# Turning the residual's last quarter on VectorE and through DRAM, in a two-layer transformer trunk

### What does this kernel compute?

```python
hn = rms_norm(h, ln_ffn_pre[i])
...
def swiglu(h, w_gate, w_up, w_down):
    return (jax.nn.silu(h @ w_gate) * (h @ w_up)) @ w_down
```

### What does the change do?

In the four crossings TensorE no longer transposes the last quarter. VectorE turns it from `h` in 32 by 32 blocks into `BQ`, ScalarE's queue writes `BQ` (512 KB) to a DRAM scratch tensor and reads it back in four transfers into `XQ`, which places the blocks; then ScalarE and VectorE make the high and low parts from `XQ` instead of PSUM.

```diff
+        BQ, XQ = zt("BQ", 32768, [P, 4, NT, 4, 32]), zt("XQ", 36864, [P, 4, NT, 4, 32])
...
             def fresh_in(q, quarter, ready):
 
 
+                if q in TURNS and quarter == 3:
+                    return
...
                 for j in range(first, 4):
-                    split(s, j)
-                    split_in(X, 2, TQ[name], 0, col, 2 * j, 4)
+                    if j == 3 and name in TURNED:
+                        k = TURNED.index(name)
+                        act.wait_ge(bq_ok, k + 1)
+                        act.dma_start(turned, BQ[:, :, :, :, :].rearrange("p q m c i -> p q (m c i)"))\
+                            .then_inc(bq_out, 16)
+                        split(s, j)
+                        act.wait_ge(bq_out, 16 * k + 16)
+                        for q in range(4):
+                            act.dma_start(XQ[32 * q:32 * q + 32, :, :, :, :].rearrange("p a m c i -> p a (m c i)"),
+                                          turned[:, q, :].rearrange("(a j) e -> j a e", a=4)).then_inc(xq_in, 16)
+                        act.wait_ge(xq_in, 64 * k + 64)
+                        for c in range(4):
+                            last = A(X[:, 12 + c, :].rearrange("p (m a i) -> p m a i", m=2, a=4),
+                                     XQ[:, :, :, c, :].rearrange("p a m i -> p m a i"), ACT.Copy,
+                                     scale=1.0 if col is None else vcol[:, col + 12 + c:col + 13 + c])
+                            if c % 2:
+                                last.then_inc(tx_hi, 1)
+                    else:
+                        split(s, j)
+                        split_in(X, 2, name, 0, col, 2 * j, 4)
                     after(j)
...
                 for j in range(4):
                     if between is None or j:
                         split(s, j)
-                    split_in(X, 2, TQ[name], 0, col, 2 * j, 4)
+                    if j == 3 and name in TURNED:
+                        for b in (6, 7):
+                            v.wait_ge(tx_hi, TQ[name] + b + 1)
+                            for c in (2 * b - 12, 2 * b - 11):
+                                for m in range(NT):
+                                    hi, lo = (t[:, 12 + c, m * P:m * P + P].rearrange("p (a i) -> p a i", a=4)
+                                              for t in X)
+                                    src = XQ[:, :, m, c, :]
...
+            def turn_quarter(k):
+
+                v.wait_ge(upd, 10 * k + 10)
+                for m in range(NT):
+                    last = V.transpose(BQ[:, :, m, :, :].rearrange("p q c i -> p c q i"),
+                                       h[:, m, 1536:D].rearrange("p (c q i) -> p c q i", c=4, q=4))
+                last.then_inc(bq_ok, 1)
...
+                def fresh_quarters(j):
+                    if j < 2:
+                        update(j + 2)
+                    if j == 1:
+                        turn_quarter(2 * layer)
...
                     if j == 1:
                         weigh(3)
                         update(3)
+                        turn_quarter(2 * layer + 1)
...
+    tensors["turned"] = nc.dram_tensor("turned", (P, 4, 256), F32, kind="Internal").ap()
```

More of the change, by code:

```diff
@@ L56 @@
 W_VG = (512 + W_GT) // 2
-TQ = {}
-_n = 0
+TURNED = ("ffn0", "ple0", "ffn1", "ple1")
+TQ, TP = {}, {}
+_n = _t = 0
 for _name, _k in (("mix0", 8), ("cqkv", 4), ("gla", 4), ("p0", 1), ("ffn0", 8), ("hid0", 22), ("ple0", 8),
                   ("mix1", 8), ("p1", 1), ("ffn1", 8), ("hid1", 22), ("ple1", 8)):
-    TQ[_name] = _n
+    TQ[_name], TP[_name] = _n, _t
     _n += _k
+    _t += 6 if _name in TURNED else _k
+TURNS = tuple(TQ[name] for name in TURNED)
 POW = ["mix0", "cqkv", "gla", "post0", "ffn0", "fpost0", "mix1", "post1", "ffn1", "fpost1"]
@@ L217, in build @@
     tok = lambda a: a.rearrange("(m p) d -> p m d", p=P)
+    turned = T["turned"]
     x_d, out_d = tok(T["x"][0]), tok(T["out"][0])
@@ L367, in build @@
         qe_ok, qt_ps, qt_sb = sem("qe_ok"), sem("qt_ps"), sem("qt_sb")
+        bq_ok, bq_out, xq_in = sem("bq_ok"), sem("bq_out"), sem("xq_in")
         cs_ps, cs_in, cs_e, cs_ok, cp_ps, pct_sb = (sem(n) for n in (
@@ L1133, in split, with split_in @@
                 A(wh[:, place % 2, 0:w], raw[:, place, 0:w], ACT.Copy).then_inc(hi_ready, 1)
-            def split_in(X, n, q, c0, col=None, b0=0, banks=2, bank0=0):
+            def split_in(X, n, name, c0, col=None, b0=0, banks=2, bank0=0):
                 for b in range(b0, b0 + n):
-                    act.wait_ge(tx_ps, q + (b + 1))
+                    act.wait_ge(tx_ps, TP[name] + (b + 1))
                     src = MB[:, bank0 + b % banks, :]
@@ L1275, in at_gap @@
                 if k == (QG, 2):
-                    split_in(XBh, 4, TQ["cqkv"], 0, 64, banks=4)
+                    split_in(XBh, 4, "cqkv", 0, 64, banks=4)
                 if k == (QG, 3):
@@ L1291, in at_gap @@
                 if k == (OUT0, 2):
-                    split_in(XBh, 4, TQ["gla"], 8, banks=4)
+                    split_in(XBh, 4, "gla", 8, banks=4)
                 if k in PP_AT:
-                    split_in(PXh, 1, TQ[f"p{PP_AT[k]}"], 0, bank0=3 * PP_AT[k])
+                    split_in(PXh, 1, f"p{PP_AT[k]}", 0, bank0=3 * PP_AT[k])
                 if k in KT_AT:
@@ L1353, in _ @@
             act.wait_ge(vt_sb, 1)
-            split_in(XAh, 1, TQ["mix0"], 0, 0, 0, 4)
+            split_in(XAh, 1, "mix0", 0, 0, 0, 4)
             act.wait_ge(raw_in[0], 16)
             A(wh[:, 0, 0:2 * W_ZC], raw[:, 0, 0:2 * W_ZC], ACT.Copy).then_inc(hi_first, 1)
-            split_in(XAh, 1, TQ["mix0"], 0, 0, 1, 4)
+            split_in(XAh, 1, "mix0", 0, 0, 1, 4)
             A(wh[:, 0, 2 * W_ZC:4 * W_ZC], raw[:, 0, 2 * W_ZC:4 * W_ZC], ACT.Copy).then_inc(hi_ready, 1)
@@ L1426, in _ @@
                     b = ffn_base(layer, g)
-                    q0 = TQ[f"hid{layer}"] + 2 * sum(GROUPS[:g])
+                    q0 = TP[f"hid{layer}"] + 2 * sum(GROUPS[:g])
                     def gate_tanh(s):
@@ L1541, in turned_in @@
                     for b in (2 * i, 2 * i + 1):
-                        act.wait_ge(tx_ps, TQ["mix1"] + b + 1)
+                        act.wait_ge(tx_ps, TP["mix1"] + b + 1)
                         for c in (2 * b, 2 * b + 1):
@@ L1554, in _ @@
                     if i == 3:
-                        split_in(XIN[1][0], 2, TQ["mix1"], 0, 32, 6, 4)
+                        split_in(XIN[1][0], 2, "mix1", 0, 32, 6, 4)
                     last = square_panel(i)
@@ L1614, in fresh_slot @@
                         split(s, j)
-                    split_in(X, 2, TQ[name], 0, col, 2 * j, 4)
+                    if j == 3 and name in TURNED:
[6 more added lines that the diff above has]
+                                    src = XQ[:, :, m, c, :]
+                                    if col is None:
+                                        last = V.tensor_tensor(lo, src, hi.bitcast(F32), ALU.subtract)
+                                    else:
+                                        last = V.scalar_tensor_tensor(lo, src, vcol[:, col + 12 + c:col + 13 + c],
+                                                                      hi.bitcast(F32), ALU.mult, ALU.subtract)
+                            last.then_inc(tx_lo, 1)
+                    else:
+                        split_in(X, 2, TQ[name], 0, col, 2 * j, 4)
                     if between is not None:
@@ L2103, in _ @@
                 update(1)
-                fresh_slot(f0, XIN[layer], f"ffn{layer}", 16 + 32 * layer, lambda j: update(j + 2) if j < 2 else None)
+                fresh_slot(f0, XIN[layer], f"ffn{layer}", 16 + 32 * layer, fresh_quarters)
                 U.loop(f0)
```

### Where does the old version spend its time?

One profiled execution on the slowest core, in us unless ns is written; L12 is line 12 of the kernel. 1 busy time (PEld: TensorE's weight loads), 2 busy tenths in 40 slices (PEclk: granted clock), 3 DMA queues, 4 the chain that ended last, 5 costly groups with the idle time before them and its releaser, 6 DMA issues.

```text
span 2399.4 us, 29798 instructions
## 1 busy us (share of the span) xinstructions
PE 2391.4 (100%) x11627; PEld 2002.5 (83%) x11627; DVE 1533.5 (64%) x1667; ACT 1048.5 (44%) x1006; POOL 20.5 (1%) x38
## 2 busy tenths in 40 slices
PE   9999999999999999999999999999999999999999
PEld 9988888888888888888888888888888888888887
DVE  5655656765466645668877777566764667457675
ACT  5455345443334334345544455453433434334453
POOL 1000100000000000000000000000000000000000
PEclk9999999999999999999999999999999999999999
DMA  8554556555665555556556633466556655565564
GB/s 263 179 170 142 180 181 214 191 196 193 193 194 194 193 194 192 172 184 224 193 183 204 198 109 116 150 228 193 192 180 205 193 192 193 193 193 184 184 211 140
DMA packets 227148, 449.10 MB, mean 187 GB/s; under 512 B 7994, under 2 KB 19522, under 8 KB 225764
## 3 DMA queue, kind: packets, MB, share of 16 engines
q1 hardware_dynamic: 225396, 440.76, 55.8%
q10 hardware_dynamic: 1648, 6.89, 0.8%
HBM read 445.51 MB, written 2.10 MB: 187 GB/s over the span
## 4 chain that ended last, share of the span: by engine, by line
PE 99%; DVE 0%; DMA 0%; ACT 0%; issue 0%; SPq 0%; ACTq 0%
PE PG L566 91%; PE MB L566 1%; PE MB L713 1%; PE MB L944 1%; PE MB L693 1%; PE MB L727 0%; PE PG L635 0%; PE PG L629 0%; PE PG L628 0%; PE MB L1097 0%; PE MB L691 0%; PE MB L695 0%; DMA raw<-in_ab_w_in 0%; PE MB L657 0%; PE MB L670 0%; PE MB L547 0%
## 5 line engine op out<-in xcount | busy, mean ns | idle before, releaser
L1584 DVE TENSOR_TENSOR whl<-raw,whl 128x2048 fp32r<-128x2048 f32 (+4 forms) x435 | 955.7, 2198 | 662.9 <-ACT whl L1133 639.5
L1133 ACT ACTIVATE whl<-raw 128x2048 fp32r<-128x2048 f32 (+4 forms) x434 | 799.4, 1843 | 1044.0 <-PE PG L566 957.0
L566 PE MATMUL PG<-whl,XBh 128*128 128x512 f32 (+1 forms) x3360 | 792.6, 386 | 0.0
L566 PE MATMUL PG<-whl,XAh 128*128 128x512 f32 (+1 forms) x3136 | 740.2, 386 | 0.6 <-ACT whl L1358 0.6
L566 PEld LDWEIGHTS PG<-whl,XBh 128*128 128x128 f32 x3360 | 622.8, 188 | 125.5 <-issue 0.2
L566 PEld LDWEIGHTS PG<-whl,XAh 128*128 128x128 f32 x3136 | 583.7, 188 | 117.5 <-issue 2.3
L566 PE MATMUL PG<-whl,XBl 128*128 128x512 f32 (+1 forms) x1680 | 411.2, 386 | 0.0
L566 PE MATMUL PG<-whl,XAl 128*128 128x512 f32 (+1 forms) x1568 | 383.9, 386 | 0.0
L566 PEld LDWEIGHTS PG<-whl,XBl 128*128 128x128 f32 x1680 | 311.0, 188 | 62.2
L566 PEld LDWEIGHTS PG<-whl,XAl 128*128 128x128 f32 x1568 | 291.5, 188 | 56.8
L2168 DVE STREAM_TRANSPOSE HT<-Hb 32x256 f32<-32x256 f32 x352 | 153.4, 436 | 5.6
(11 more groups left out here) (365 smaller groups left out, 1032.2 us busy)
## 6 DMA issues: line engine op xcount, KB each, us to landing
raw<-in_ffn_w_gate SPq DMA_DIRECT2D x88, 1024.0 KB, 5.1
raw<-in_ffn_w_up SPq DMA_DIRECT2D x88, 1024.0 KB, 5.2
raw<-in_ffn_w_down SPq DMA_DIRECT2D x64, 1024.0 KB, 5.0
raw<-in_nsa_w_in SPq DMA_DIRECT2D x36, 1024.0 KB, 5.0
raw<-in_ple_w_gate SPq DMA_DIRECT2D x32, 1024.0 KB, 5.0
raw<-in_ab_w_in SPq DMA_DIRECT2D x24, 1024.0 KB, 5.3
raw<-in_ffn_w_down SPq DMA_DIRECT2D x32, 768.0 KB, 4.3
raw<-in_ab_w_out SPq DMA_DIRECT2D x16, 1024.0 KB, 5.1
```

The costliest lines, as they stand in the source:

```text
L566: return mm(bank(m), X[x][:, chunk, m * P:(m + 1) * P], w[:, k, c * ncol:(c + 1) * ncol], start=x == 0 and w is wh and c == 0 and pos in ( ...
L1133: A(wh[:, place % 2, 0:w], raw[:, place, 0:w], ACT.Copy).then_inc(hi_ready, 1)
L1584: V.tensor_tensor(wl[:, k, 0:w], raw[:, place, 0:w], wh[:, k, 0:w].bitcast(F32), ALU.subtract).then_inc(lo_ready, 1)
```

### How long did it take before?

| | us |
|---|---|
| median of 3 runs | 2401.37 (2401.33 to 2401.71) |
| span of the profiled execution | 2399.4 |
| TensorE busy | 2391.4 (100%) |
| VectorE busy | 1533.5 (64%) |
| ScalarE busy | 1048.5 (44%) |
| share of TensorE in the chain that ended last | 99% |
| main load queue, share of the 16 DMA engines | 55.8% |
| granted TensorE clock | full speed in every slice |

### Did it help?

Slower: a run takes 1.3% more time than it did.

The changed kernel took 2432.67 us (median of 4 runs, 2432.05 to 2435.47) against 2401.35 us before: 31.3 us more, a ratio of 1.0132 with a 95% interval of 1.0121 to 1.0144. It is slower, and by more than the range allowed. That interval is about 3 us wide to either side.

The account below looks back on a forecast made before the run. The prediction took TensorE to set the time. Net of the transposes' gain and the waits, plus 1.5 us per FFN crossing and 2.5 per gate crossing made about 8 us: 2409 us, range 2400 to 2423.

Parts of the forecast that it names:

- The gain: Four crossings: taking out the last quarter's eight transposes gives TensorE back 0.8 to 0.9 us each, 3.2 to 3.6 in all.
- The third unit was to wait for VectorE: Each crossing: the turns delay the third quarter's low half to near 377.8 us, so TensorE's third unit waits 0.9 us.
- The pair of turns: VectorE, behind the update ending at 372.4 us: two 128x512 block turns, put at 1.7 us by free size.
- The direction and the place of the wait: Kernel slower (chance 0.67); TensorE's last unit waits 1 to 2 us for the returning quarter in the first FFN crossing.
- the price of the reads: Quarter's return from DRAM in four transfers: 3.6 us, perhaps 1 us more, there near 382 us in the first FFN crossing.
- 1 us for issue and pieces: Reads of the last quarter: perhaps 1 us extra for issue and for 1 KB pieces beside the weight stream.
- The write, priced at 3.6 us: Last quarter, turned by 374.1 us, goes out to DRAM by 377.7, priced like a 512 KB load.
- the forecast was 1.5 us in an FFN crossing and 2.5 us in a gate crossing: Net loss per crossing; gate crossings have about 1 us less because a weighing pass precedes the last update; about 8 in all.
- the way past 2420 us: Trips through DRAM: with contention they could take 6 us each, and the kernel's time goes past 2420 us.
- The forecast by length alone: VectorE's 128x512 turns: scaled by free size from 436 ns for a 32x256 turn, a pair at 1.7 us.

### Why was the prediction wrong?

The main cause of the 31.3 us is the trip through DRAM. With the write and the reads left out, and all else as changed, the kernel took 2401.99 us, 0.6 us more than before. TensorE ran without a gap in the crossings before; now its last unit waits for the quarter to come back, 3.6, 7.7, 3.5 and 7.9 us in the four crossings, 22.6 us in all.

What was right. The gain was put at 3.2 to 3.6 us at most, since eight transposes hold TensorE for 0.8 us a crossing. The third unit was to wait for VectorE, which is held up by the turning, and to eat that gain: the waits are 0.4 to 0.5 us in the FFN crossings and 1.0 to 1.1 in the gate crossings (forecast 0.9), and the run without the trip shows the two cancel. The pair of turns was put at 1.7 us and took 1.31. The direction and the place of the wait, the last unit behind the reads, were right too.

Where it failed. The step is the price of the reads. The prediction took the median landing time of a 512 KB load, 3.6 us, added 1 us for issue and pieces, and so had the quarter back 4.6 us after the write. It took 7.6 us in the first FFN crossing and 9.2 in the first gate crossing, 7.2 and 10.1 in the second of each. That is nearly 16 us over the price in the four together, of the 23.7 us between the forecast of 2409 and the 2432.7 measured. The write, priced at 3.6 us, took 2.65 and 2.9 in the FFN crossings and 4.9 and 4.2 in the gate crossings, which nearly cancels. Two things make up the difference in the reads:

- The weight stream. VectorE's splits free a weight buffer just then, and 1 MB loads start beside the reads; the DMA engines are 93 to 95% busy over the stretch of the reads. With those loads cut to an eighth the reads took 4.4 and 5.1 us, the engines were 57% busy, and the kernel took 2414.6 us: 18 us of the 31. The 3.6 us was taken from loads that run with little or nothing beside them (the first is issued at 331.5 us and lands at 335.0, the next load starts at 336.9), and the main load queue keeps the engines only 56% busy on average. A mean share hides that the crossing is the busy moment (rows below). The Trainium skill, in DMA: Bandwidth & Descriptors, section Issuing engines are not separate DMA queues, says that transfers started by different engines run on the same 16 DMA engines and interleave. These runs agree: a read on ScalarE's queue took 7.6 us beside loads on SyncE's queue and 4.4 us beside small ones.
- Four transfers in place of one. A single read of the same 512 KB took 5.9 and 7.1 us, and the kernel 2424.1 us, against 2433.5 with four plain reads. The prediction allowed for issue time in the 1 us, and this alone was 1.6 to 3.1 us a crossing. The 1 KB pieces, which it suspected as well, cost nothing that shows: with 4 KB pieces the four reads took 7.55 and 9.25 us and the kernel 2433.5 us.

The 18 us and the 9.4 us are not to be added up: each was measured with the other cause in place, and one read with a quiet stream was not tried.

The kernel before already showed two warnings. Its DMA engines were 77% busy in the first FFN crossing, over the stretch in which the reads now run, and in the first gate crossing 90% over that of the write and 70% over that of the reads. Its page also lists other 512 KB loads, at the kernel's start, at more than twice the price taken (stretch, TensorE busy and count, granted clock, DMA share, GB/s; then an issue row of the page):

```profile
376.00:384.00 8.00, 8.00 (x41) 1.00 0.77 258
1102.00:1107.00 5.00, 5.00 (x27) 1.00 0.90 338
1107.00:1117.00 10.00, 10.00 (x45) 1.00 0.70 244
...
h<-in_x SPq DMA_DIRECT2D x4, 512.0 KB, 8.2
```

Even with the quiet stream, and four reads, the kernel stayed 13.2 us above before: two dependent transfers, 2.65 and then 4.4 us in the FFN crossing, are near the slack of that crossing (0.39 us wait) and beyond that of the gate crossing, where the write alone took 4.4 us and TensorE waited 3 us. There a 1 MB load of the gate's bias is issued on the same queue 2 us ahead of the write. The write is longer there (4.2 to 4.9 us against 2.65 to 2.9) with the stream full or quiet, so the weight loads do not explain it; that the bias load does was not tried and stays open.

A second term was missing altogether: the clock. In the waits of the gate crossings the granted clock fell from 1.0 to 0.5, that is from 2.4 to 1.2 GHz, and in the second FFN crossing it fell 0.4 us after the wait's end. The 16 matmuls behind the last unit's wait, from the start of the first to the start of the row behind them, took 6.20 us in the first gate crossing (1122.08 to 1128.28), 5.34 in the second FFN crossing and 5.29 in the second gate crossing, against 4.07 in the first FFN crossing (385.14 to 389.21) at full clock: 4.6 us in all. The Trainium skill's TensorE: Matmul & The Clock Gate, in Part 1: The HAM clock gate, says that an idle engine falls to 1.2 GHz and has to earn 2.4 GHz back by being busy. The gate crossings agree, with waits of 7.7 and 7.9 us. The FFN crossings show that the length of a wait alone does not settle it: one of 3.6 us left the clock at 1.0, one of 3.5 us was followed by a fall.

The sum from the trace: 22.6 us behind the reads, 3.0 behind VectorE, 4.6 for the clock, less 3.2 for the transposes (0.79 us each time), is 27.0 of the 30.9 us between the two profiled spans. The rest lies in the same four crossings. Measured from the 16 matmuls ahead of the third unit's wait to the second unit behind the crossing, TensorE's rows are 4.7, 10.8, 5.2 and 10.2 us longer than before, 30.8 us in all, where the forecast was 1.5 us in an FFN crossing and 2.5 in a gate crossing. What the sum leaves out is one wait of 0.34 us for ScalarE and matmuls that follow one another more slowly right behind a wait: the 16 of the first FFN crossing took 4.07 us at full clock where 16 took 3.64 us in the kernel before. The prediction did name the way past 2420 us (trips of 6 us each), but gave it as the far end, when the FFN reads took longer than that and the gate reads half as long again.

### What carries over to other kernels?

Price a transfer that sits on the critical path by what else is in the DMA queues at that very moment, not by the median landing time of its kind; look at the DMA share in a window where it will run, and at which buffers come free there. Where the busiest engine already runs without a gap, sending 0.8 us of its work through a write, a read and two engines needs more slack than two dependent transfers take, here 7 us at the least and 10 to 14 us beside the weight stream. Count the clock with the wait: a TensorE gap of nearly 8 us cost another 1.2 to 2.1 us afterwards.

### What the hardware did that was not expected

- The same 512 KB written as four transfers whose pieces of 1 KB go to scattered rows took 10.9 us (first FFN crossing) and 12.0 us (first gate crossing) against 2.65 and 4.9 us as one transfer of whole rows; the kernel took 2454.2 us. Read as four transfers, 1 KB and 4 KB pieces made no difference (7.6 and 7.55 us). Whether the write is slow by its pieces or by being four transfers was not separated.
- In the first gate crossing TensorE went idle at 1114.4 us; the granted clock was 1.00 until 1117.1 and 0.50 from there. TensorE started again at 1122.1 us, and the clock was back at 1.00 only at 1127.4. In the second gate crossing it fell 4.35 us after TensorE went idle, where it had taken 2.7 us here.
- A 128x512 turn in 32 by 32 blocks on VectorE took 0.67 to 0.71 us, against 0.44 us for a 32x256 turn: about 1.6 times as long for twice the length and four times the partitions. The forecast by length alone, 0.87 us each, was too high.
